# A two-layer token mixer with FFN on eight cores: the convolution's Newton steps, the next norm, the input copies and the selection mask at other places in the order

### What is the reference?

```python
for l in range(2):
    h = rms_norm(x, pre_mix_norm[l])
    z = h @ w_in[l]              # 1932 columns: conv value and gate, pool, sgu u and v, q, 6 k/v, branch gates
    y_conv = silu(layer_norm(causal_conv(c_val * sigmoid(c_gate), width=31) + conv_b))   # 256 channels
    y_pool = pool_group(p_in)    # means over 2, 4, 8, 16 tokens, minus the token, times a small matrix
    y_sgu = gelu(s_u) * (w_s @ layer_norm(gelu(s_v)) + b_s)          # chunks of 128 tokens
    y_nsa = nsa_group(...)       # compressed attention, which also picks 8 blocks per query;
                                 # attention over those blocks; attention over a window of 512
    x = x + rms_norm(concat([y_conv, y_pool, y_sgu, y_nsa]) @ w_out[l], post_mix_norm[l])
    f = square(relu(rms_norm(x, pre_ffn_norm[l]) @ ffn_w1[l]))       # 1024 -> 4096
    x = x + rms_norm(f @ ffn_w2[l], post_ffn_norm[l])
```

### What was edited?

- GpSimd runs the three Newton steps of the convolution's layer norm at score steps 1, 2, 3 and no longer at 3, 7, 11. VectorE's `conv_scale` goes from step 17 to 20, ScalarE's Tanh from 18 to 21, `conv_silu` from 20 to 23.
- The next unit's input norm: guess and Newton from step 11 to 14, the four scalings from steps 16 to 19 to steps 22 to 25, the reload of x from step 20 to 26.
- Half of the 32 input copies of a unit are issued by GpSimd, the others by SyncE as before.
- The transposes of the selection mask come right after the convolution, into bank 3, and VectorE's copy into `qx` with them; before they came behind sgu, in bank 0.
- On VectorE, the second pooling goes behind `ckT`, the value norm behind the selection; `tv` lies in `hn` and no longer in `oacc`.

```diff
-    rows += [(("conv", 0), 7.0), (("conv", 1), 7.0), (None, 1.5), (("stat", 0), 0.5), (("stat", 1), 0.5)]
-    rows += [(("pool", 0), 0.3), (("pool", 1), 0.3), (None, 1.5), (("sgu", 0), 1.7), (("sgu", 1), 1.7), (("sel", 0), 0.4), (None, 1.0)]
+    rows += [(("conv", 0), 7.0), (("conv", 1), 7.0), (("sel", 0), 0.4), (None, 1.5), (("stat", 0), 0.5), (("stat", 1), 0.5)]
+    rows += [(("pool", 0), 0.3), (("pool", 1), 0.3), (None, 1.5), (("sgu", 0), 1.7), (("sgu", 1), 1.7)]
...
-        tv = oacc
+        tv = hn[:].rearrange("p i d -> p (i d)")[:, 0:2048].bitcast(F32).rearrange("p (i c) -> p i c", i=4)
...
+        def wait_copy(q, u, ch):
+            q.wait_ge(*dve_feat.at(u, 2 * ch + 1))
+            if u:
+                q.wait_ge(*pe_conv.at(u - 1, 1))
+                q.wait_ge(*dve_conv.at(u - 1, "out"))
+                q.wait_ge(*pe_ot.at(u - 1))
...  # sync_program
                         for s in range(4):
-                            for b in range(4):
+                            for b in range(2):
                                 dma(out=G[32 * s:32 * s + 32, 4 * ch + b, :], in_=gT[32 * b:32 * b + 32, ch, s:s + 540]).then_inc(*gcopy[ch].inc(u))
...
-                    yield mt(u, "s", N1 + 18, 5)
+                    yield mt(u, "s", N1 + 24, 5)
                     for i in range(4):
                         load_x(u, i, "res")
...  # pool_program
+                    todo += [("copy", ch, mt(u, "feat", 2 * ch + 1, 3)) for ch in range(2)]
-                    todo += [("v", 0, mt(u, "B", 3, 4))] + [("conv", k, mt(u, "s", 3 + 4 * k, 4)) for k in range(3)]
+                    todo += [("v", 0, mt(u, "B", 3, 4))] + [("conv", k, mt(u, "s", 1 + k, 4)) for k in range(3)]
-                        todo.append(("n1", 0, nt(u + 1, N1 + 9, 2)))
+                        todo.append(("n1", 0, nt(u + 1, N1 + 12, 2)))
...
+                        elif what == "copy":
+                            wait_copy(q, u, k)
+                            for s in range(4):
+                                for b in range(2, 4):
+                                    dma(out=G[32 * s:32 * s + 32, 4 * k + b, :], in_=gT[32 * b:32 * b + 32, k, s:s + 540]).then_inc(*gcopy_p[k].inc(u))
...  # pe_program, right behind the convolution (removed behind sgu)
+                    yield mt(u, "sel", 0)
+                    q.wait_ge(*dve_imp.at(u, "selb"))
+                    for ti in range(4):
+                        t = T.transpose(psb[64:96, 3, ti * 128:(ti + 1) * 128], selb[:, ti, :], identb[:])
+                    t.then_inc(*pe_sel.inc(u))
...  # scores(n)
-                            q.wait_ge(*(dve_sel.at(u) if n == 0 else act_pool.at(u, 1)))
+                            q.wait_ge(*act_pool.at(u, n))
...  # act_program
-                        if n == 18:
+                        if n == 21:
                             yield mt(u, "s", n - 1, 2)
                             q.wait_ge(*dve_conv.at(u, "z"))
...  # dve_program
-                    if n == N1 + 9:
+                    if n == N1 + 12:
                         yield nt(u + 1, n, 1)
                         n1_guess(u + 1)
-                    elif N1 + 14 <= n < N1 + 18:
+                    elif N1 + 20 <= n < N1 + 24:
                         yield nt(u + 1, n, 1)
-                        n1_scale(u + 1, n - N1 - 14)
+                        n1_scale(u + 1, n - N1 - 20)
...
-                        if n == 17:
+                        if n == 20:
                             yield mt(u, "s", n, 1)
                             conv_scale()
-                        if n == 20:
+                        if n == 23:
                             yield mt(u, "s", n, 1)
                             conv_silu()
                         if n in ends:
                             yield mt(u, "s", n, 2)
                             head_out(*ends[n])
```

More of the change, by code:

```diff
@@ L337, in build_program @@
         gcopy = [dma_signal(f"gcopy{ch}") for ch in range(2)]
+        gcopy_p = [dma_signal(f"gcopy_p{ch}") for ch in range(2)]
         pe_hn = signal("pe_hn")
@@ L467, in mixer @@
                         yield mt(u, "feat", 2 * ch + 1, 3)
[L468 to L472, removed]
+                        wait_copy(q, u, ch)
                         for s in range(4):
-                            for b in range(4):
+                            for b in range(2):
                                 dma(out=G[32 * s:32 * s + 32, 4 * ch + b, :], in_=gT[32 * b:32 * b + 32, ch, s:s + 540]).then_inc(*gcopy[ch].inc(u))
@@ L775, in mixer @@
                         q.wait_ge(*gcopy[ch].at(u))
+                        q.wait_ge(*gcopy_p[ch].at(u))
                         q.wait_ge(*wpk_in.at(l))
@@ L780, in mixer @@
                         t.then_inc(*pe_conv.inc(u, ch))
+                    yield mt(u, "sel", 0)
[3 more added lines that the diff above has]
+                    t.then_inc(*pe_sel.inc(u))
                     for k in range(2):
                         yield mt(u, "stat", k)
+                        if k:
+                            q.wait_ge(*dve_sel.at(u))
                         q.wait_ge(*(dve_conv.at(u, "bf") if k == 0 else act_conv.at(u, "sq")))
@@ L808, in mixer @@
                         t.then_inc(*pe_sgu.inc(u, pr))
[L810 to L815, removed]
                     steps = STEPS[g]
@@ L947, in squares @@
                     q.wait_ge(*pe_hn.at(u - 1, "mix", i))
+                    q.wait_ge(*dve_vtok.at(u - 1, 3))
                     if u > 1:
@@ L982, in mixer @@
                         if u:
-                            q.wait_ge(*act_nsab.at(u - 1))
                             q.wait_ge(*dve_gate.at(u - 1))
@@ L1248, in mixer @@
                     if u:
-                        q.wait_ge(*gcopy[0].at(u - 1))
-                        q.wait_ge(*gcopy[1].at(u - 1))
+                        for ch in range(2):
+                            q.wait_ge(*gcopy[ch].at(u - 1))
+                            q.wait_ge(*gcopy_p[ch].at(u - 1))
                         q.wait_ge(*pe_cmp.at(u - 1, "hid"))
@@ L1340, in values_norm, with pooling @@
                             V.scalar_tensor_tensor(vtok[:, i, :], tv[:, i, :], nv[:, 0, i:i + 1], bc[:, 1, :], op0=ALU.mult, op1=ALU.add).then_inc(*dve_vtok.inc(u, i))
[L1343 to L1347, removed]
+                    def pooling(ch):
                         Pn = tmpA[:, 2 + ch, :]
@@ L1382, in mixer @@
                         t.then_inc(*dve_mixed.inc(u, ch))
+                    yield mt(u, "feat", 5, 2)
+                    pooling(0)
                     r0 = 32 * g
@@ L1402, in mixer @@
                     V.tensor_copy(kcmpT[:, r0:r0 + 32], psb[0:64, 0, 0:32]).then_inc(*dve_cmp.inc(u, "kT"))
+                    yield mt(u, "ckT", 0, 2)
+                    pooling(1)
                     yield mt(u, "cp", 3, 1)
@@ L1406, in mixer @@
                     q.wait_ge(*dve_gate.at(u))
-                    q.wait_ge(*dve_vtok.at(u, 3))
                     q.wait_ge(*dve_mixed.at(u, 1))
@@ L1417, in mixer @@
                     after()
+                    if u:
+                        q.wait_ge(*act_nsab.at(u - 1))
                     V.tensor_tensor(oacc[:].rearrange("p t (h d) -> p h t d", h=4), ov[:, :, :, 0:64], cden[:, 2].unsqueeze(3).to_broadcast([128, 4, 4, 64]), op=ALU.mult).then_inc(*dve_imp.inc(u, "out"))
@@ L1432, in mixer @@
                     V.tensor_scalar(selb[:], imp[:], NEG, None, op0=ALU.mult).then_inc(*dve_imp.inc(u, "selb"))
-                    yield mt(u, "conv", 1, 2)
+                    yield mt(u, "conv", 0, 1)
+                    values_norm()
+                    yield mt(u, "sel", 0, 1)
+                    q.wait_ge(*pe_sel.at(u))
+                    V.tensor_copy(qx[64:96, :, :], psb[64:96, 3, 0:512].unsqueeze(1).to_broadcast([32, 4, 512])).then_inc(*dve_sel.inc(u))
+                    yield mt(u, "sel", 0, 3)
                     q.wait_ge(*act_conv.at(u, "hf", 1))
@@ L1456, in mixer @@
                         V.tensor_tensor(uT[:, pr, :], ps[:, 2 + pr, :], uT[:, pr, :], op=ALU.mult).then_inc(*dve_sgu.inc(u, pr))
-                    yield mt(u, "sel", 0, 1)
-                    q.wait_ge(*pe_sel.at(u))
-                    V.tensor_copy(qx[64:96, :, :], psb[64:96, 0, 0:512].unsqueeze(1).to_broadcast([32, 4, 512])).then_inc(*dve_sel.inc(u))
                     def conv_scale():
```

### What does the profiler show before the change?

The page is one execution under the profiler, slowest core; times in us unless marked ns, Lnnn a source line. Parts: engine busy times, 40 slices in busy tenths (PEclk is TensorE's granted clock), DMA queues, the critical chain, the costliest instruction groups (busy, mean ns, idle before and its releaser), DMA issues.

```text
span 1916.3 us, 31907 instructions; the slowest of 8 cores (1886.7 to 1916.3 us)
## 1 busy us (share of the span) xinstructions
PE 1643.5 (86%) x10584; PEld 790.9 (41%) x10584; DVE 810.4 (42%) x1635; ACT 831.3 (43%) x1685; POOL 379.3 (20%) x697
## 2 busy tenths in 40 slices
PE   4657998998799977998998888899889998899797
PEld 2323433444344433544434443344434443454343
DVE  4534542355414643044553364334642354413422
ACT  3244354453454435644344344454345542564211
POOL 2230232121401213012140112211240111300110
PEclk9758998999899998999998999899999998999998
DMA  9813976799658996479967998659965699536996
GB/s 174 172 45 85 182 148 143 138 181 203 140 86 150 180 192 147 80 144 166 196 125 162 162 180 176 150 106 179 207 127 130 132 167 236 100 70 129 199 158 127
DMA packets 91758, 286.19 MB, mean 149 GB/s; under 512 B 14000, under 2 KB 22960, under 8 KB 91600
## 3 DMA queue, kind: packets, MB, share of 16 engines
q0 software_dynamic: 54832, 188.73, 61.5%
q1 hardware_dynamic: 36192, 95.38, 15.1%
q10 hardware_dynamic: 576, 0.06, 0.0%
HBM read 430.42 MB, written 33.55 MB: 242 GB/s over the span
## 4 chain that ended last, share of the span: by engine, by line
PE 56%; DMA 15%; DVE 9%; issue 6%; ACT 6%; SPq 4%; POOL 4%; DVEq 0%; ACTq 0%; POOLq 0%
PE ps L929 18%; PE ps L914 13%; PE ps L888 6%; DMA RG<-gT 6%; DMA ws<-ffn_w 6%; SPq L475 4%; PE ps L682 3%; PE ps L833 3%; PE ps L853 2%; DMA kwin<-sgu_b 2%; PE ps L831 2%; PE ps L702 2%; ACT PT L1082 2%; PE ps L779 1%; DMA wm<-w_feat 1%
## 5 line engine op out<-in xcount | busy, mean ns | idle before, releaser
L929 PE MATMUL ps<-ws,fT 128*128 128x512 bf16 x2048 | 500.2, 383 | 13.2 <-DMA ws<-ffn_w 13.2
L914 PE MATMUL ps<-hT,ws 128*128 128x512 bf16 x2048 | 493.1, 391 | 17.1 <-DMA ws<-ffn_w 11.1
L1082 ACT ACTIVATE PT<-ps 128x512 bf16<-128x512 f32 (+3 forms) x544 | 254.5, 494 | 231.3 <-PE ps L853 180.6
L642 POOL DMA_DIRECT2D ws<-ffn_w x256 | 139.6, 546 | 1082.2 <-PE ps L929 606.1
L1555 DVE TENSOR_TENSOR fT<-yb 128x512 bf16<-128x512 f32 x256 | 186.4, 737 | 339.1 <-ACT yb L1124 338.2
L914 PEld LDWEIGHTS ps<-hT,ws 128*128 128x128 bf16 x2048 | 195.5, 100 | 260.4 <-issue 56.8
L929 PEld LDWEIGHTS ps<-ws,fT 128*128 128x128 bf16 x2048 | 188.5, 98 | 208.2 <-issue 20.8
L1124 ACT ACTIVATE yb<-ps 128x512 f32<-128x512 f32 x256 | 152.6, 597 | 274.1 <-PE ps L914 266.6
L853 PE MATMUL ps<-vaug,PT 128*128 128x65 bf16 x1648 | 140.7, 197 | 72.3 <-DVE RG L1488 72.0
L853 PEld LDWEIGHTS ps<-vaug,PT 128*128 128x128 bf16 x1648 | 105.6, 100 | 116.3 <-issue 80.3
L702 PE MATMUL ps<-hT,wm 128*128 128x512 bf16 x504 | 117.5, 381 | 5.8 <-ACT gth L990 2.4
(11 more groups left out here) (228 smaller groups left out, 1898.0 us busy)
## 6 DMA issues: line engine op xcount, KB each, us to landing
ws<-ffn_w POOLq DMA_DIRECT2D x256, 512.0 KB, 7.4
xm<-x SPq DMA_DIRECT2D x32, 512.0 KB, 6.1
wm<-w_out POOLq DMA_DIRECT2D x32, 512.0 KB, 11.9
x_d<-xm SPq DMA_DIRECT2D x32, 512.0 KB, 6.8
xf<-x_d SPq DMA_DIRECT2D x32, 512.0 KB, 11.1
xm<-x_d SPq DMA_DIRECT2D x32, 512.0 KB, 23.2
wm<-w_feat POOLq DMA_DIRECT2D x28, 512.0 KB, 10.4
RG<-gT SPq DMA_DIRECT2D x256, 33.8 KB, 11.1
```

The source lines that it names most:

```text
L642: dma(out=ws[:, n % NWS, :], in_=src).then_inc(*ws_in[n % NWS].inc(v, k))
L914: t = T.matmul(ps[:, 4 + n % 4, :], lhsT=w, rhs=hT2[:, c, :], start=(c == 0), stop=(c == 7))
L929: t = T.matmul(ps[:, 4 + ti, :], lhsT=fT[:, s8 * 4 + c, ti * 128:(ti + 1) * 128], rhs=ws[:, slot, c * 512:(c + 1) * 512], start=(s8 == 0 a ...
L1082: A.activation(out=PT[:, N % NPT, 0:ncol], in_=ps[:, n % 2, 0:ncol], func=AF.Exp, scale=SCALE).then_inc(*act_p.inc(N))
```

### How fast was the old version?

| | before |
|---|---|
| median of 3 runs (lowest to highest) | 1914.94 us (1907.14 to 2032.47) |
| the profiled execution's own time, and its span | 1917.5 us, 1916.3 us |
| TensorE (PE) busy | 1643.5 us, 86% |
| VectorE (DVE) busy | 810.4 us, 42% |
| ScalarE (ACT) busy | 831.3 us, 43% |
| GpSimd (POOL) busy | 379.3 us, 20% |
| DMA queue of GpSimd, share of 16 engines | 61.5%, 188.73 MB |
| DMA queue of SyncE, share of 16 engines | 15.1%, 95.38 MB |
| chain that ended last | PE 56%, DMA 15%, DVE 9%, issue 6%, ACT 6% |

### What was expected?

The prediction took TensorE, busy 86% of the span, to bound the kernel. Its terms, -45 + 6 - 14 - 7 + 15 = -45 us, led to a forecast of 1868 us, range 1843 to 1902 us.

### Did it help?

Change in run time: -1.1%.

| | before | after |
|---|---|---|
| median (lowest to highest) of 7 runs each | 1911.69 us (1903.59 to 2032.47) | 1888.59 us (1885.08 to 1896.44) |
| the profiled execution's own time, and its span | 1917.5 us, 1916.3 us | 1896.44 us, 1895.2 us |
| TensorE busy | 1643.5 us, 86% | 1635.8 us, 86% |
| GpSimd busy | 379.3 us, 20% | 455.1 us, 24% |
| chain that ended last | PE 56%, DMA 15%, DVE 9% | PE 61%, DMA 16%, DVE 8% |

The ratio of the times, after to before, is 0.9893, 95% interval 0.987 to 0.9915: faster by 1.1%, less than half of the 2.5% that was forecast, though the time itself lies inside the forecast range.

The account below looks back on a forecast made before the run.

Parts of the forecast that it names:

- The largest wait is that for VectorE's reading of banks 2 and 3: Value products in the score steps: of 72.0 us waited for VectorE in 24 places, about 45 us come back.
- The 6 us taken off for the first group of a layer: Scalings there now stand ahead of the next end, at step 26; 6 us were taken off the gain.
- Halving SyncE's share: SyncE issues 256 copies one by one; halving them takes about 14 us off the convolution's 21.2 us of waits.
- The mask's wait: TensorE's wait for the selection mask, 7.8 us, should go almost whole; counted as 7 us of gain.
- GpSimd's issues keep weight loads back: 16 more DMAs a unit on GpSimd, some 9 us without weight loads starting; some 10 us more weight waits.
- the later reload of x: Reload of x in the score steps, moved later by the change: about 5 us of cost.
- The way to a slower kernel: Copies and Newton row delay weights some 10 us every unit, convolution still waits: about 1955 us; chance of slower 0.06.
- the weight term: Extra TensorE waits for weights from GpSimd's added issues and copies queued among weight loads: some 10 us.

### Why was the prediction right in direction and wrong in size?

The kernel took 1888.59 us, before 1911.69 us. The forecast was 1868 us, 1843 to 1902 us, so the time lies in the range, but about half of the 45 us of gain that it was added up to is missing. (1914.94 us, the time known then, less 45 us is 1870 us; the forecast said 1868.)

The main cause, shown: moving the convolution's scaling and the next norm behind the first reading-out of the heads makes this kernel faster, and letting GpSimd issue half of the convolution's input copies, at the place that the change gives them in its stream, takes about half of that gain away again. The first part alone, put into the old kernel, took 0.978 of its time (95% interval 0.969 to 0.987). The whole change without GpSimd's copies took 0.978 (0.975 to 0.982), and the whole change 0.989 (0.987 to 0.992). With GpSimd's copies TensorE waits 54.7 us for FFN weights as the mean of the cores, with SyncE issuing them all 19.9 us, and in the old kernel 20.5 us.

Point by point:

- **"The largest wait is that for VectorE's reading of banks 2 and 3; about 45 us come back, less 6."** Right. It fell from 72.2 to 23.5 us, by 48.7. The 6 us taken off for the first group of a layer did not come: on core 0 no wait of this kind is longer than 2.1 us any more. What the sum lacked: TensorE's waits for ScalarE's exponentials of the scores grew from 18.9 to 29.5 us (to 28.0 us with the moves in the score steps alone, so they come with these), and some 38 us stayed. That this is close to the 39 us of the forecast is luck: the larger gain and the new wait cancel.
- **"Halving SyncE's share takes away about 14 us of waits for the copies."** The size was right, 17.8 to 2.6 us, but the credit was not. With all copies on SyncE and the rest of the change in place the wait was 3.7 us. The split was hardly needed. With the moves in the score steps alone the wait for copies stays at 17.4 us, so what shortens it is among the other parts of the change (the moved mask, the reordered pooling and value norm on VectorE); which of them, and how, was not run. Longer waits of the convolution for VectorE's `oacc` (12.0 us, before 7.1) explain at most 5 of these 14 us.
- **"The mask's wait goes almost whole, 7 us."** Right: 7.8 us to none.
- **"GpSimd's issues keep weight loads back: some 10 us more of weight waits."** This is the step that failed, by its size: 34.2 us. The mechanism was named, and its 9 us a unit were counted, but the price was put at 10 us for the whole kernel, as if the ring of four weight tiles had room for it. It has little: in unit 5 GpSimd's next loads were issued 4 to 6.5 us later than before, into a stretch in which the DMA engines are full for 30 us, and TensorE then stood 6.61 us for weights. Over the units the change adds nothing in the first, 0.8 us in the second, and 3.3 to 8.0 us in each of the other six. Runs with the copies on either engine and the loads of x early or held divide the 34 us roughly: the copies on GpSimd cost 24 to 26 us, and SyncE's loads of x, which start earlier once it has fewer copies, 9 to 11 us. The bytes aren't the main cause: with copies of 8 columns in place of 540 the weight waits were 50.8 us. The place is a part of it: with GpSimd's copies behind its loads of the feature stage the ratio was 0.977 (0.968 to 0.986), as low as without them, while the weight waits were 46.2 us. And a part comes with the copies whatever they move and wherever they stand in GpSimd's stream: in the last unit, which has no next x to load, the weight waits were 8.1 to 8.4 us in all these runs with GpSimd's copies, and none with all copies by SyncE. Whether it is GpSimd's time for the issues, some 8 us a unit, that holds the weights there, or the copies' places in its DMA queue, stays open.
- **"About 5 us from the later reload of x."** Nothing: the waits for VectorE's `xm` were 9.5 us before and 9.4 us after.
- **The way to a slower kernel, copies and the Newton row delaying the weights by some 10 us a unit.** It was half real. The copies, with the earlier loads of x, did it by up to 8 us a unit; the Newton row didn't: with the moves in the score steps alone, which hold it, the weight waits were 22.4 us.

With the weight term at its measured 34 us and no cost for x, the forecast's own sum is -45 + 6 - 14 - 7 + 34 = -26 us. The measured difference of the medians is -23 us. The terms for the banks and the copies in that sum are near for the reasons told above, in part by luck.

The Trainium skill, in "Trainium Kernel Development and Optimization", section "Key Constraints", says that DMAs of all issuing engines run on the same 16 DMA engines and interleave, and that issuing from several of them saves only the time of the issues. By that rule the split should buy issue time and no transfer time. The runs agree: SyncE's row of copies in unit 5 shrank from 22.39 us for 32 to 12.86 us for 16, the full stretch that follows reads a DMA share of 1.04 to 1.07 with the split and 1.05 to 1.07 before, and the kernel was faster without the split.

### What carries over to other kernels?

GpSimd was 20% busy here, and its time was not free, since its stream feeds a ring of weights: price an extra instruction in such a stream by how long it holds the next load, in the stage where the DMA engines are full, and multiply by the times it comes up. Before spreading DMAs over another issuing engine, see what the first one does with the time it gains: here it brought its next loads forward into the same full stretch. And when a change has several parts, forecast each part's wait by itself; here one part carried nearly all of the gain and another gave about half of it away.

### What did the runs show of the hardware?

- The mean DMA share hides full stretches. Over the span about three quarters of the DMA engines' time is used, while in unit 5 the share read 1.04 to 1.07 for 30 us on end. How late a load lands in such a stretch is not fixed by the share: the next lines are the times from issue to landing of the 512 KB weight loads in 50 us of this stage of unit 5 on core 0, after (6 loads) and then before (9 loads), with a full stretch in both:

```profile
DMA to landing us min/median/max: 10.7/19.6/22.5
```

```profile
DMA to landing us min/median/max: 6.8/10.4/12.7
```

- A DMA that moves 0.5 KB held GpSimd as long as one that moves 33.8 KB: 128 of either took 63.1 us of GpSimd. TensorE's waits for weights were nearly the same with them, 50.8 and 54.7 us.
